# Gate and up weights of a mixture of experts loaded and released in quarters instead of halves

**Trace summary.** The page is one execution under the profiler, slowest core; times in us unless marked ns, Lnnn a source line. Parts: engine busy times, 40 slices in busy tenths (PEclk is TensorE's granted clock), DMA queues, the critical chain, the costliest instruction groups (busy, mean ns, idle before and its releaser), DMA issues.

```text
span 2038.7 us, 23716 instructions
## 1 busy us (share of the span) xinstructions
PE 1922.3 (94%) x9147; PEld 1213.6 (60%) x9147; DVE 623.8 (31%) x1141; ACT 510.9 (25%) x961; POOL 118.6 (6%) x146
## 2 busy tenths in 40 slices
PE   7999999999999899997999999989999899998994
PEld 6777777877788777786544535444444445354441
DVE  3223335873655175845101101010110101010116
ACT  3222233132333454234111111111111111011113
POOL 0000000000000000000000000000000000000000
PEclk9999999999999999998999999999999999999997
DMA  6233332423333532527999999999999999999994
GB/s 243 104 114 114 113 113 103 154 83 113 134 113 124 203 139 73 181 95 295 381 415 427 427 417 427 417 427 427 416 428 418 424 427 414 427 424 419 424 417 181
DMA packets 114274, 570.75 MB, mean 280 GB/s; under 512 B 18306, under 2 KB 37422, under 8 KB 86318
## 3 DMA queue, kind: packets, MB, share of 16 engines
q1 hardware_dynamic: 97006, 528.05, 64.2%
q0 software_dynamic: 14400, 34.63, 4.6%
q10 hardware_dynamic: 2816, 7.37, 1.0%
HBM read 547.95 MB, written 38.83 MB: 288 GB/s over the span
## 4 chain that ended last, share of the span: by engine, by line
DMA 31%; PE 31%; DVE 2%; ACT 1%; SPq 1%; issue 1%; POOLq 0%; ACTq 0%
DMA gu<-in_w_up 29%; PE mwide L1621 14%; PE obank L1028 8%; PE mwide L1636 2%; PE mwide L1815 2%; DMA gu<-scratch_yt 1%; DMA xbc<-scratch_xbcT 1%; PE mwide L1875 1%; SPq L1735 0%; DVE h L2063 0%; DVE h L2057 0%; PE mwide L1612 0%; PE obank L1065 0%; PE obank L1082 0%; PE obank L1153 0%
## 5 line engine op out<-in xcount | busy, mean ns | idle before, releaser
L1621 PE MATMUL mwide<-gu,xT 128*64 128x512 f32 x2048 | 464.1, 608 | 47.5 <-DMA gu<-in_w_up 44.3
L1621 PEld LDWEIGHTS mwide<-gu,xT 128*64 128x64 f32 x2048 | 147.3, 140 | 359.6 <-issue 284.4
L319 PE MATMUL bank<-xhi,whi 128*128 128x512 f32 x704 | 283.2, 402 | 6.1 <-issue 5.1
L319 PE MATMUL bank<-xlo,whi 128*128 128x512 f32 x704 | 275.8, 392 | 0.0
L319 PE MATMUL bank<-xhi,wlo 128*128 128x512 f32 x704 | 275.2, 391 | 0.0
L1636 PE MATMUL mwide<-dn,hid_sb 128*64 128x512 f32 x1024 | 226.8, 595 | 1.4 <-DVE hid_sb L2005 1.4
L1815 PE MATMUL mwide<-gain,hT 128*128 128x256 f32 x992 | 219.2, 379 | 0.0
L1815 PEld LDWEIGHTS mwide<-gain,hT 128*128 128x128 f32 x992 | 186.4, 190 | 24.0
L573 DVE TENSOR_TENSOR wlo<-raw,whi 128x2048 fp32r<-128x2048 f32 x53 | 121.5, 2292 | 178.9 <-ACT whi L431 178.7
L1642 DVE COPY token<-slot_token 128x1 int32 (+1 forms) x31 | 4.8, 154 | 539.4 <-PE mwide L1612 539.4
L319 PEld LDWEIGHTS bank<-xhi,whi 128*128 128x128 f32 x704 | 132.9, 189 | 45.7 <-issue 19.5
(11 more groups left out here) (338 smaller groups left out, 2014.9 us busy)
## 6 DMA issues: line engine op xcount, KB each, us to landing
dn<-in_w_down SPq DMA_DIRECT2D x64, 2048.0 KB, 16.1
gu<-in_w_gate SPq DMA_DIRECT2D x64, 2048.0 KB, 18.0
gu<-in_w_up SPq DMA_DIRECT2D x64, 2048.0 KB, 22.7
raw<-in_w_in SPq DMA_DIRECT2D x52, 1024.0 KB, 4.9
raw<-in_w_out SPq DMA_DIRECT2D x16, 1024.0 KB, 5.2
gain<-in_ple_gate_w SPq DMA_DIRECT2D x8, 2048.0 KB, 17.7
gu<-scratch_yt SPq DMA_DIRECT2D x8, 1024.0 KB, 15.8
scratch_qkT<-stage POOLq DMA_DIRECT2D x16, 256.0 KB, 3.8
```

Of the source, the lines that this page charges most:

```text
L319: last = pe.matmul(acc[t][:], b[:, kk, cut], a[:, kt, :], start=first, stop=final)
L1621: last = pe.matmul(hid[side * CAP:(side + 1) * CAP, :], xT[:, kt, :], gu[j][:, side, kk, :], start=(kt == 0), stop=(kt == DK - 1))
```

**Starting point.**

| what | value |
|---|---|
| median of three runs | 2035.91 us |
| the profiled execution, its own time | 2040.69 us |
| its span | 2038.7 us |
| TensorE matmul busy | 1922.3 us (94%) |
| VectorE, ScalarE busy | 623.8 us (31%), 510.9 us (25%) |
| moved by DMA | 570.75 MB, mean 280 GB/s |
| chain that ended last | DMA 31%, TensorE 31% |
| of it gate/up loads of the experts | 29% |

**Reference program.**

```python
def grouped_moe(h, router_w, router_b, w_gate, w_up, w_down):
    ...
    def run(args):
        xblk, e = args
        return (jax.nn.silu(xblk @ w_gate[e]) * (xblk @ w_up[e])) @ w_down[e]

    yb = lax.map(run, (xb, block_expert)).reshape(cap, d)
    ...

def reference(x, p, w_in, ...):
    h = x
    for i in range(DEPTH):
        mix = hybrid_mixer(h, w_in[i], ...)
        h = layer_norm(ALPHA * h + mix, ln1_g[i], ln1_b[i])
        ffn = grouped_moe(h, router_w, router_b, w_gate[i], w_up[i], w_down[i])
        ple = jax.nn.sigmoid(h @ ple_gate_w[i]) * (p[i] @ ple_w[i])
        h = layer_norm(ALPHA * h + ffn + ple, ln2_g[i], ln2_b[i])
    return h
```

**Change tried.** Each half `gu[j]` is split once more along its rows per partition: `GU_PARTS` is 2, so a part has 4 of the 8 rows of 2 KB that a partition holds of a matrix. A load moves 1 MB in runs of 8 KB where it moved 2 MB in runs of 16 KB. Every part has its own semaphore for its arrival, TensorE waits for a part and then runs the 16 passes on it, and it counts `gu_used` once per part. SyncE waits for the release of each part on its own. The loads of the results at the end and ScalarE wait for the same points as before, with the counts adapted. The order of the matmuls is unchanged.

```diff
@@ -809,6 +809,8 @@
 
 GU_CHUNKS, DN_CHUNKS = 2, 2
 KG = DK // GU_CHUNKS
+GU_PARTS = 2
+PG = KG // GU_PARTS
 FT = D_FF // P
 FC = FT // DN_CHUNKS
 HW = D // 2
...
@@ -986,9 +988,11 @@
                     chunk(n)
 
                 def gate_and_up(j):
-                    for side_, v in enumerate((w_gate, w_up)):
-                        sp.dma_start(keep.gu[j][:, side_], v[0, 0, j * KG * P:(j + 1) * KG * P, :].rearrange("(p k) n -> p k n", p=P)) \
-                            .then_inc(keep.gu_here[j], 16)
+                    for q in range(GU_PARTS):
+                        own = slice(q * PG, (q + 1) * PG)
+                        for side_, v in enumerate((w_gate, w_up)):
+                            rows = v[0, 0, j * KG * P:(j + 1) * KG * P, :].rearrange("(p k) n -> p k n", p=P)
+                            sp.dma_start(keep.gu[j][:, side_, own], rows[:, own]).then_inc(keep.gu_here[j][q], 16)
 
                 for j in range(DN_CHUNKS):
                     sp.wait_ge(split_ready, HALF + CH + 2 * j + 2)
...
@@ -1612,10 +1616,10 @@
                 last = pe.transpose(turn[half][:, kk * P:(kk + 1) * P], xg[:, start:start + KG * (P - 1) + 1:KG], k.ident[:])
             last.then_inc(done, 1)
 
-    def hidden(pe, j):
-
-
-        for kk in range(KG):
+    def hidden(pe, j, parts=range(GU_PARTS)):
+
+
+        for kk in range(parts[0] * PG, (parts[-1] + 1) * PG):
             kt = j * KG + kk
             for side in range(2):
                 last = pe.matmul(hid[side * CAP:(side + 1) * CAP, :], xT[:, kt, :], gu[j][:, side, kk, :],
...
@@ -1729,10 +1733,12 @@
         def gate_and_up(e):
             for j in range(GU_CHUNKS):
 
-                sp.wait_ge(gu_used, GU_CHUNKS * (e - 1) + j + 1)
-                for side, v in enumerate((wg, wu)):
-                    rows = v[e, j * KG * P:(j + 1) * KG * P, :].rearrange("(p k) n -> p k n", p=P)
-                    sp.dma_start(gu[j][:, side], rows).then_inc(gu_here[j], 16)
+                for q in range(GU_PARTS):
+                    own = slice(q * PG, (q + 1) * PG)
+                    sp.wait_ge(gu_used, GU_PARTS * (GU_CHUNKS * (e - 1) + j) + q + 1)
+                    for side, v in enumerate((wg, wu)):
+                        rows = v[e, j * KG * P:(j + 1) * KG * P, :].rearrange("(p k) n -> p k n", p=P)
+                        sp.dma_start(gu[j][:, side, own], rows[:, own]).then_inc(gu_here[j][q], 16)
 
         def down_weights(e):
             for j in range(DN_CHUNKS):
...
@@ -1766,9 +1772,9 @@
 
         for i in range(2):
             sp.wait_ge(y_stored[i], STORED * (N_EXP // 2))
-        sp.wait_ge(gu_used, GU_CHUNKS * LAST + 1)
+        sp.wait_ge(gu_used, GU_PARTS * (GU_CHUNKS * LAST + 1))
         results(0, 0)
-        sp.wait_ge(gu_used, GU_CHUNKS * N_EXP)
+        sp.wait_ge(gu_used, GU_PARTS * GU_CHUNKS * N_EXP)
         results(1, 0)
         for n in range(2):
             results(n, 1)
...
@@ -1824,13 +1830,14 @@
             for i in range(TT):
                 e = TT * n + i
                 for j in range(GU_CHUNKS):
-                    pe.wait_ge(gu_here[j], 32 * (e + 1))
-                    if j == 0:
-                        for half in range(2):
-                            pe.wait_ge(x_out[half], e + 1)
-
-                        pe.wait_ge(hid_out, e + 1)
-                    hidden(pe, j).then_inc(gu_used, 1)
+                    for q in range(GU_PARTS):
+                        pe.wait_ge(gu_here[j][q], 32 * (e + 1))
+                        if j == 0 and q == 0:
+                            for half in range(2):
+                                pe.wait_ge(x_out[half], e + 1)
+
+                            pe.wait_ge(hid_out, e + 1)
+                        hidden(pe, j, [q]).then_inc(gu_used, 1)
                 final = isinstance(n, int) and i == TT - 1
                 if not final:
                     pe.wait_ge(x_here, 16 * (e + 2))
...
@@ -1917,7 +1924,7 @@
             for i in range(TT):
                 e = TT * n + i
 
-                act.wait_ge(gu_used, GU_CHUNKS * (e + 1))
+                act.wait_ge(gu_used, GU_PARTS * GU_CHUNKS * (e + 1))
                 act.activation(both_sb[:], hid[:], ACT.Copy).then_inc(hid_out, 1)
                 final = isinstance(n, int) and n == TURNS - 1 and i == TT - 1
                 if not final:
...
@@ -2202,7 +2209,7 @@
                     keep.b_tok, keep.cbm, keep.rinv = allocate(own, "b_tok", [P, STATE]), allocate(own, "cbm", [P, P]), allocate(own, "rinv", [P, SEQ])
                 keep.xg, keep.pw = allocate(above, "xg", [2 * CAP, HW]), allocate(above, "pw", [P, KP, UW])
                 keep.x_here, keep.emb_here = semaphore("mx_here"), semaphore("emb_here")
-                keep.gu_here = [semaphore(f"gu_here{j}") for j in range(GU_CHUNKS)]
+                keep.gu_here = [[semaphore(f"gu_here{j}{q}") for q in range(GU_PARTS)] for j in range(GU_CHUNKS)]
                 keep.dn_here = [semaphore(f"dn_here{j}") for j in range(DN_CHUNKS)]
                 keep.tiles = expert_tiles(nc, keep)
                 run_mix(nc, k, x, p, w_out, ln1_g, ln1_b, router_w, router_b, w_gate, w_up, w_down, ple_w, ple_gate_w,
```

**Effect.** New time over old: 1.0051, so slower.

The changed kernel takes 2047.35 us (median of five runs, 2045.12 to 2048.73) against 2035.91 us before (now also five runs, 2033.04 to 2038.95): a ratio of 1.0051, with a 95% interval of 1.0041 to 1.0062. The medians are 11.4 us apart; the ratio makes it 10.4 us, 8.3 to 12.6 us by its interval. Ratios compare fast runs only, and all runs here were fast but two of the four with loads into 64 partitions. The profiled execution has a span of 2046.7 us where the one before had 2038.7 us.

A forecast was written before the change was run, and what follows sets the result against it. The prediction took the DMA engines to bound the expert stage, with TensorE following. From 2035.9 us it took off 1 us for filled idle DMA time and added 3 us for transfer shape: about 2038 us, range 2030 to 2046.

The forecast's parts named there:

- DMA sets the pace of the expert stage: Expert stage: DMA engines bound it, busy share 1.01 at 425 and 428 GB/s in both full windows, and TensorE follows.
- Finer waits bring nothing: Expert stage: requests about 3.5 us sooner only wait longer in full queues; TensorE's idle time is cut smaller, not shortened.
- The rival, that smaller waits spare a third of the 44.3 us: Expert stage: busy share hides slack, smaller waits cut TensorE's wait for gate/up weights, giving 2021 us; chance of faster 0.13.
- A gain of 1 us at the two ends: First expert and near the end: idle DMA time gets filled, 0.5 us at each, together -1 us.
- 3 us for the shape of the transfers: Loads of 31 experts: 8 KB runs in 1 MB transfers cost 1.4 to 5.8 us, taken as 3 us.
- The prediction's rival of 1.5% more transfer time for packets and transfers that cost more: Expert loads: each 8 KB packet and transfer costs more, 1.5% of 610 us, giving 2044 us; chance of slower 0.24.

**Why the prediction was wrong.**

It forecast 2038 us, no change beyond 0.3%, with a range of 2030 to 2046 us. Measured were 2047.35 us, 0.51% slower by the ratio. The main cause is the one that it named and priced too low: gate and up weights come in 8 KB packets and not in 16 KB ones, in a stage in which the DMA engines are full. With the runs of 8 KB alone, in the old 2 MB transfers and with the old waits, the kernel took 2046.40 us against 2036.84 us.

- **DMA sets the pace of the expert stage: right.** The busy share is 1.01 before and after. Kernels with all gate/up loads into 128 partitions and the old order of matmuls differ as their packets do. With 16 KB runs a window of two experts has 427 GB/s and the kernel takes 2036.84 us, with 8 KB runs 422 GB/s (three kernels) and about 2046 us, with 4 KB runs 415 GB/s and 2064.76 us. TensorE set the pace only where its matmuls were put in a worse order.
- **Finer waits bring nothing: right, as far as the runs tell.** With the changed transfers and the old coarse waits the kernel took 2045.95 us (ratio 1.0042, 1.0025 to 1.0059), with the finer ones 2047.35 us (1.0051, 1.0041 to 1.0062). A sooner request only waits longer, as predicted: the same 1 MB loads landed 16.2 us (gate) and 19.5 us (up) after their issue with the coarse waits, 22.5 and 25.5 us with the finer ones. TensorE's waits for gate/up weights were 44.3 us in 27 pieces before and 48.0 us in 45 pieces after. The rival, that smaller waits spare a third of the 44.3 us, fell. From the two ratios, anything between a gain of 2 us and a cost of 6 us stays open for the finer waits, an estimate.
- **A gain of 1 us at the two ends: the steps are there, the sum too small to be seen.** Counted from TensorE's first expert pass, the first load is asked for 4.3 us sooner, as predicted, and the down weights behind it only 0.8 us sooner. In between the queues run dry, with a DMA share of 0.73 from 990 to 995 us where it was 1.03. At the end 378 GB/s before, from 1970 to 1980 us, answer to 424 GB/s after, from 1975 to 1985 us, while the first results are asked for at 1971.92 and 1979.58 us. That is 1.1 us of DMA time, an estimate, and the time of the whole kernel does not resolve it.
- **3 us for the shape of the transfers: this is the term that failed.** It measured about 10 us: 9.6 us with the 8 KB runs alone. The step took the rate of 8 KB packets from one window of 5 us, in which the result loads moved 424 GB/s, and put it beside 425 and 428 GB/s of windows of 31 us. Windows of 5 us scatter by more than the difference that was sought. From 1940 to 1970 us of the kernel before, with a DMA share of 0.98 to 1.03, six in a row read 424, 433, 423, 426, 436 and 416 GB/s. An engine moves about 16 packets of 8 KB in 5 us, and one more or less on every engine is 0.13 MB, or 26 GB/s. Even in 12 us the result loads read 425 GB/s in the kernel before (from 1984 us) and 419 GB/s in the changed one (from 1990 us).

The last three of those six windows:

```profile
1955.00:1960.00 5.00, 5.00 (x26) 1.68 (x24) 0.68 (x3) 0.60 (x1) 0.00 (x0) 1.00 1.00 426
1960.00:1965.00 5.00, 5.00 (x26) 1.72 (x24) 2.42 (x7) 0.60 (x1) 1.00 (x1) 1.00 1.03 436
1965.00:1970.00 5.00, 5.00 (x26) 1.52 (x24) 0.00 (x0) 0.00 (x0) 0.00 (x0) 1.00 0.98 416
```

A better price stood in the long windows of the kernel before. One holds no embedding load, the next a whole one, 2.25 MB in packets of 1 KB:

```profile
1271.00:1302.00 31.00, 30.30 (x145) 14.82 (x145) 3.30 (x8) 4.93 (x13) 2.37 (x2) 1.00 1.01 427
1302.00:1333.00 31.00, 30.31 (x145) 14.84 (x145) 3.29 (x8) 4.93 (x13) 2.38 (x2) 1.00 1.03 410
```

As 16 KB packets those 2.25 MB would be 9 per engine, as 1 KB packets they are 144. The window lost 31 us x (427 - 410) / 427 = 1.2 us, an estimate of 9.1 ns for each of the 135 added. Times the 1152 packets that the change adds per engine that is 10.5 us, and with the gain of 1 us a forecast of 2045.4 us. By the medians the runs gave 9.3 ns (8 KB runs alone), 9.1 ns (4 KB runs alone), 7.9 ns (the changed transfers with the old waits) and 9.9 ns (the change). The prediction's rival of 1.5% more transfer time for packets and transfers that cost more, 2044 us, was this mechanism near its true size, though its second half, a cost of each transfer, did not show; it should have been the likeliest case.

The Trainium skill, "DMA: Bandwidth & Descriptors", section "Why small descriptors are slow (HBM only)", gives each packet a fixed overhead of about 3 cycles and each DMA operation 32 bytes of descriptor metadata. The direction agrees with these runs, which measured 8 to 10 ns for each added packet. The Trainium skill, same page, section "Measured (HBM→SBUF, 128 partitions, SWDGE, issued from GpSimd)", reads about 10.5 ns per packet from tiny transfers on another issue path, close to what these runs found for full-size packets. The rule of the Trainium skill in that section, to batch to 1 MiB or more, is met by the changed transfers too, and here it was the run length inside a transfer that cost time.

What stays open: whether the price is the packet itself or the new place in DRAM that each packet begins at, since the runs changed both together.

**What to carry to other kernels.**

Where the DMA engines are full, finer loads buy no time and their shorter runs cost some: count the packets that a change adds per engine and multiply by the price that the runs show, here 8 to 10 ns, also between 16 KB and 8 KB. Read such a price from windows of several tens of us that differ in packet size, not from one of 5 us. Before splitting a transfer along its partitions or regrouping matmuls, check what the old form gave for free: here 427 in place of 220 GB/s, and 464.1 in place of 726.5 us of matmuls.

**What the runs showed that had not been expected.**

- Two transfers into 64 partitions each, in place of one into 128, ran at 220 GB/s with a DMA share of 1.02 (10 us with nothing else but some gather and scatter packets), and the kernel took 1.3729 times its time. A busy share of 1 says that packets are under way on every engine, not that the bandwidth is used. The Trainium skill, "SBUF — State Buffer", section "Door 1: The DMA port swizzle (why `[64,N]` ≈ `[32,N]`)", says that partitions 0 to 63 reach only 8 of the 16 ports and puts the limit at about 218 GB/s; this agrees with the 220. By the Trainium skill, same page, section "Can I just issue two DMAs to hit both halves?", two such transfers serialize; the rate agrees, as it stayed at 220 GB/s with the loads of both halves asked for back to back.
- With the gate passes before the up passes, and not in turn, TensorE's busy time for the same 2048 passes was 726.5 us where it had been 464.1 us, at 595 ns for one, and the kernel took 2252.09 us. The Trainium skill, "TensorEngine Tiling (Array Packing)", section "Key Properties", says that different tiles of the array can run weight loads and matmuls in parallel. A pass here has 64 columns of weights, and the measured gap fits that the old order used two tiles in turn; no run shows the tiles themselves.
- With shorter waits TensorE's granted clock no longer dipped. In the kernel before, a wait of 4.34 us for weights was followed by 32 passes in 8.78 us, where 7.09 us is usual, and the granted clock read 0.50 from 1217 to 1219 us, the 1.2 GHz level. In the changed kernel no wait for gate/up weights was longer than 2.1 us and the granted clock was 1.00, the 2.4 GHz level, in every window of 31 us between 992 and 1984 us. With the same transfers and the old coarse waits the dips came back, to 0.94 and 0.89 in some windows, and the gate/up matmuls were busy 465.4 us and not 455.7 us. It changed nothing in the time, as DMA set the pace.
